# A hybrid decoder layer: the first stage takes its modulation in pieces of both halves, and the last norm moves one tile back

## The chip, the cores and the metric

The kernel runs on one core of one Trainium2 chip. The metric is the device time of one execution in microseconds (us), the median of several executions. The five engines of the core run their own instruction streams: TensorE (PE, with its weight loads as PEld), VectorE (DVE), ScalarE (ACT), GpSimd (POOL) and SyncE (SP), which here only issues DMAs. They meet at semaphores. All data and all arithmetic are float32. On TensorE one float32 product leaves two records in the trace.

## The reference

One layer of a decoder, for a prompt of 512 tokens and for 8 sample tokens (520 rows of 1024 numbers in all). Cut to what matters here:

```
mod   = silu(c) @ w_ada + b_ada                  # c: 1 + 8 rows; w_ada: 1024 x 6144
shift, scale, gate, shift2, scale2, gate2 = split(mod, 6)
h     = layernorm(x) * (1 + scale) + shift       # the scaled tokens
z     = h @ w_in                                 # 2864 columns, for four kinds of mixers
mix   = concat(rwkv(z), nsa(z), dsa(z), conv(z))
x1    = layernorm(alpha * x + gate * (mix @ w_out)) * ln1_g + ln1_b
y     = top-4-of-32 experts (clamped SwiGLU) of x1, modulated by shift2, scale2
out   = layernorm(alpha * x1 + gate2 * y) * ln2_g + ln2_b
```

Two places of it matter: the first (from `c`, `x` and `w_ada` to the first columns of `z`) and the last (the sum with the experts' bias and the last layernorm).

## The kernel before

Every stage is a block of its own with a barrier behind it, and within a block the order on each engine is the order in which the code issues. The first block is `block_front`, the last `block_moe`.

**The first stage** (`block_front`). `w_ada` is cut into NP = 12 pieces of W = 512 columns. The first FIRST = 4 are loaded at once, three into `ada_ring` and the fourth into a piece of `vec` that is free there. Pieces 0 and 1 hold the 1024 columns of the shift, pieces 2 and 3 those of the scale. `ada(j)` (L487) multiplies piece j by the turned silu(c) (`cT`): 8 row tiles k, and in each four column groups of 128 that go to partitions 32c to 32c+31 of one PSUM bank. `evac_ada(j)` (L606) adds the bias, and 1 for the scale, into `mod`. When all four are there, TensorE turns them (L580), so that the features stand on the partitions; one VectorE copy (L631) brings them to `modT`, two operations (L634, L635) scale and shift the 8 sample tokens, and eight (L637, one for each tile of 128 features) scale and shift the prompt tokens in `hT`; each gives `h_ok`.

Before that, VectorE takes mean and variance of the tokens (L618 to L625), TensorE turns them (L572), and ScalarE copies them to `hT` (L428).

The projection then runs over 23 chunks of up to 128 columns of `w_in`. Each is 8 row tiles k times two halves of 260 tokens, that is 16 products, and leaves 32 records at L594. In chunk 0 the tile k waits for `h_ok` k + 1. Behind some of the odd chunks one of the other eight pieces of `w_ada` is multiplied. `w_in` comes in 13 pieces, mostly of 256 columns, the first of 128; the first three are requested ahead of anything else of that ring. The SP queue asks in this order: c, x, the four pieces of `w_ada`, three pieces of `w_in`, small parameters, three more pieces of `w_ada`.

**The end** (`block_moe`). The tiles are taken in the order sample tokens (8 rows), then four prompt tiles (128 rows each). TensorE computes the experts' bias for each: `bias(s)` is two products of 512 columns (L2736), in the order s = 0, then the gate's broadcast (L2744), then s = 2, 3, 1, 4; s = 1 and the broadcast share a pair of banks. `gather_sum(s)` on VectorE waits for that product and for the experts' sum from DRAM, and does three passes (L3067, L3069, L3070). ScalarE then takes the variance (L2801 to L2804), and `norm_rows(s)` does a reciprocal and two passes (L3078 to L3080). The wait in `gather_sum` is

```python
v.wait_ge(y_mm, (1, 4, 4, 4, NR)[s])
```

so that the first prompt tile (s = 1) needs four of the five `bias` products, those of s = 0, 2, 3 and 1.

## Time and profile before

| | |
|---|---|
| median of 3 runs | 1983.83 us (1976.61 to 1986.08) |
| the profiled execution | 1982.49 us |
| its span | 1980.7 us |
| mean granted TensorE clock, 1.0 is full speed | 0.879 |
| PE busy | 1594.0 us, 80% of the span |
| DVE busy | 899.0 us, 45% |
| ACT busy | 246.3 us, 12% |
| POOL busy | 330.8 us, 17% |

The span runs from the first to the last instruction of the core; the execution lasts 1.8 us longer. Busy shares are means over very different stages, so they say little on an edit at the two ends of the kernel. What counts there is which wait ends last, and that is read from the instructions in order of time.

### The profile page before, as it was taken

To read this page: it belongs to the slowest core of one execution; us is meant where nothing else is said; L and a number is where in the kernel's file an instruction comes from. 1 tells how busy PE (TensorE), PEld (TensorE's weight loads), DVE (VectorE), ACT (ScalarE), POOL (GpSimd) and SP (SyncE) were. 2 spreads that over 40 slices of the span, in tenths; PEclk is the share of its full clock that TensorE was granted. 3 is DMA by queue.
4 is the path that set the end of the run, shared out by engine and by line. 5 is a ranking of instruction groups with operands and counts; after the bars stand their busy time and mean duration, and the time that the engine had idled before them with its cause. 6 is when DMAs were issued, how large, how long until landed. Compare 5 with 4: busy or idle time off the path is not lost.

```text
span 1980.7 us, 51944 instructions
## 1 busy us (share of the span) xinstructions
PE 1594.0 (80%) x21022; PEld 1105.1 (56%) x21023; DVE 899.0 (45%) x2277; ACT 246.3 (12%) x642; POOL 330.8 (17%) x573
## 2 busy tenths in 40 slices
PE   4999988797777549779977599789799898988673
PEld 4888788674452324456644366456466565655341
DVE  3254255556876666844422234234344333433226
ACT  1211121054451000100000000000000000000002
POOL 2000000042114000012221122122122222212110
PEclk9999999695687679789998799889899999999885
DMA  9752000326001509389999999999994789998993
GB/s 333 241 191 64 19 34 1 136 104 261 0 1 44 213 1 341 132 338 406 403 406 412 409 398 392 410 408 407 406 403 172 287 327 406 406 406 319 409 402 141
DMA packets 129557, 524.35 MB, mean 265 GB/s; under 512 B 11662, under 2 KB 38211, under 8 KB 94982
## 3 DMA queue, kind: packets, MB, share of 16 engines
q1 hardware_dynamic: 109022, 474.06, 60.2%
q0 software_dynamic: 17520, 48.11, 8.2%
q10 hardware_dynamic: 2944, 1.20, 0.3%
q8 instruction: 49, 0.80, 0.2%
q14 instruction: 22, 0.18, 0.0%
HBM read 502.29 MB, written 23.15 MB: 265 GB/s over the span
## 4 chain that ended last, share of the span: by engine, by line
PE 29%; DMA 15%; SPq 11%; DVE 5%; issue 3%; ACT 0%; DVEq 0%; POOLq 0%
PE ps L2691 18%; DMA wd<-in_moe_wd 12%; PE ps L2704 10%; SPq L2396 7%; SPq L2402 4%; DMA wgu<-in_moe_wgu 1%; DMA h_dram<-wgu 1%; DMA wd<-in_w_out 1%; DVE sg L2878 1%; DVE wgu L3079 0%; DVE wgu L3080 0%; PE ps L2666 0%; DMA xg<-h_dram,rowtok 0%; DVE wgu L3070 0%; DVE wgu L3069 0%
## 5 line engine op out<-in xcount | busy, mean ns | idle before, releaser
L2691 PE MATMUL ps<-wgu,xTm 128*32 128x256 f32 x10112 | 602.9, 396 | 90.7 <-DMA wgu<-in_moe_wgu 86.2
L2691 PEld LDWEIGHTS ps<-wgu,xTm 128*32 128x32 f32 x10112 | 400.6, 115 | 282.7 <-issue 146.8
L3024 DVE STREAM_TRANSPOSE acts<-ps 128x256 f32<-128x256 f32 x158 | 71.1, 450 | 451.6 <-PE ps L2691 451.6
L2704 PE MATMUL ps<-wd,aT 128*32 128x256 f32 x2528 | 165.3, 405 | 82.1 <-issue 44.7
L2704 PEld LDWEIGHTS ps<-wd,aT 128*32 128x32 f32 x2528 | 93.4, 115 | 150.7 <-issue 125.2
L594 PE MATMUL ps<-hT,w_ring 128*128 128x260 f32 (+2 forms) x768 | 174.1, 387 | 2.0 <-DVE hT L637 2.0
L594 PEld LDWEIGHTS ps<-hT,w_ring 128*128 128x128 f32 (+2 forms) x768 | 140.5, 185 | 31.3 <-issue 4.3
L2849 POOL DMA_INDIRECT outbuf<-orow,sidx x79 | 126.5, 1602 | 126.8 <-DVE orow L3050 119.0
L3050 DVE TENSOR_TENSOR orow<-ps,slot_gate 128x256 f32<-128x256 f32 x79 | 33.6, 425 | 195.7 <-PE ps L2704 193.8
L2839 POOL COPY gidx<-rowtok 128x1 int32 (+1 forms) x79 | 14.6, 184 | 643.2 <-DVE xTm L3017 643.2
L2789 ACT ACTIVATE ones<-acts 128x128 f32<-128x128 f32 x79 | 24.5, 310 | 758.9 <-DVE acts L3028 758.9
L2835 POOL DMA_INDIRECT xg<-h_dram,gidx x79 | 80.3, 1017 | 62.2 <-POOL gidx L2839 61.4
L2704 PE MATMUL ps<-mixT,aT 128*32 128x256 f32 x1312 | 79.2, 379 | 1.5 <-issue 1.5
L3026 DVE TENSOR_TENSOR acts<-acts,biasT 128x256 f32<-128x256 f32 x158 | 67.2, 425 | 23.8 <-DVE acts L3024 12.3
L2704 PE MATMUL ps<-room,aT 128*32 128x256 f32 x1216 | 73.5, 379 | 2.3 <-issue 2.3
L972 PE MATMUL ps<-par_buf 128*128 128x128 f32 (+1 forms) x480 | 60.9, 290 | 7.5 <-DVE par_buf L1150 5.5
L972 PEld LDWEIGHTS ps<-par_buf 128*128 128x128 f32 x480 | 58.6, 203 | 9.4 <-DVE par_buf L1150 6.4
L2704 PEld LDWEIGHTS ps<-mixT,aT 128*32 128x32 f32 x1312 | 50.3, 110 | 22.3 <-issue 2.2
L1563 PE MATMUL ps<-dg,Pw 128*128 128x128 f32 x240 | 45.5, 354 | 20.6 <-ACT dg L1621 16.3
L1563 PEld LDWEIGHTS ps<-dg,Pw 128*128 128x128 f32 x240 | 39.6, 253 | 36.3 <-ACT dg L1621 24.0
L2704 PEld LDWEIGHTS ps<-room,aT 128*32 128x32 f32 x1216 | 46.8, 110 | 21.5 <-issue 3.2
L2789 ACT ACTIVATE sg<-acts 128x128 f32<-128x128 f32 x79 | 24.4, 309 | 261.3 <-DVE acts L3028 261.3
(664 smaller groups left out, 1806.7 us busy)
## 6 DMA issues: line engine op xcount, KB each, us to landing
wgu<-in_moe_wgu SPq DMA_DIRECT2D x128, 2048.0 KB, 26.3
wd<-in_moe_wd SPq DMA_DIRECT2D x32, 2048.0 KB, 34.7
room<-in_moe_wd SPq DMA_DIRECT2D x16, 2048.0 KB, 32.2
mixT<-in_moe_wd SPq DMA_DIRECT2D x16, 2048.0 KB, 32.5
ada_ring<-in_w_ada SPq DMA_DIRECT2D x11, 2048.0 KB, 9.4
w_ring<-in_w_in SPq DMA_DIRECT2D x10, 1024.0 KB, 6.0
mixT<-in_x_prompt SPq DMA_DIRECT2D x1, 2048.0 KB
vec<-in_w_ada SPq DMA_DIRECT2D x1, 2048.0 KB, 21.0
```

The source lines that it names most:

```text
L594: mm = pe.matmul(ps[0:w, b + a, 0:HALF], w_ring[:, n % RING_IN, k, i * 128:i * 128 + w], hT[:, k, a * HALF:(a + 1) * HALF], start=(k == 0) ...
L972: m = pe.matmul(ps[:, out_bank, h * w:(h + 1) * w], lhs(h), rhs(h), start=True, stop=True)
L1563: m = pe.matmul(ps[:, 4 + r, k * 128:(k + 1) * 128], P[:, n % 3, r, k * 128:(k + 1) * 128], dg[:, n % 2, r, :], start=True, stop=True)
L2396: sp.dma_start(G["wgu"][b][:, 2 * q:2 * q + 2].rearrange("p k s n -> p k (s n)"), io["moe_wgu"][0, ds(e, 1), q * 256:q * 256 + 256, :] .re ...
L2402: sp.dma_start(G["wd"][b][p].rearrange("p (k n) -> p k n", n=D), io["moe_wd"][0, ds(e, 1), p * 512:p * 512 + 512, :] .rearrange("a (k p) n ...
L2691: m = pe.matmul(ps[32 * c:32 * c + 32, p, 0:256].rearrange("r (s j f) -> r s j f", s=2, j=4), xT[:, k, :], blocks[:, :, p, :, c, :], start ...
L2704: m = pe.matmul(ps[32 * c:32 * c + 32, 6, 0:256], aT[:, k, :], wd[b][k // 4][:, k % 4, 256 * c:256 * c + 256], start=(k == 0), stop=(k == ...
L2789: nc.scalar.activation(sg[p], hx[:, p, 0:4, :], ACT.Sigmoid, scale=1.702).then_inc(sg_ok, 1)
L2835: nc.gpsimd.indirect_dma_start(xg[:], None, h_rows, bass.IndirectOffsetOnAxis(ap=idx, axis=0))\
L2849: nc.gpsimd.indirect_dma_start(y_rows, bass.IndirectOffsetOnAxis(ap=sidx[:, 0:1], axis=0), orow[:], None, compute_op=ALU.add).then_inc(r_s ...
L3024: v.transpose(gs[:, p], ps[:, p, 0:256]).then_inc(gu_ev, 1)
L3026: TT(h, gs[:, p].rearrange("p (a n) -> p a n", a=8), b, ALU.add).then_inc(t_rd, 1)
```

## The change

In the first stage:

- Each of the first four pieces of `w_ada` now holds 256 columns of the shift and the 256 columns of the scale that belong to the same features. It comes in two DMAs, each of 256 columns (rows of 1 KB instead of 2 KB in DRAM). The bias comes in eight DMAs on ScalarE's queue instead of four.
- The SP queue asks for the first piece of `w_in` between pieces 1 and 2 of `w_ada`.
- VectorE adds the bias in two operations on 64 partitions each, the lower without and the upper with the 1.
- TensorE turns each piece by itself (`turn_mod(j)`). Pieces 0 and 1 are turned ahead of chunk 0. Inside chunk 0, ahead of k = 4, it multiplies and turns piece 2, and ahead of k = 6 piece 3. Each turn waits for VectorE's copy of the piece before (`modT_ev`), and VectorE goes through the pieces one by one: bias, copy, sample tokens, two tiles of prompt tokens.

At the end, `norm_rows` of the sample tokens comes behind `gather_sum` of the first prompt tile.

```diff
             def ada_weights(j):
-                if j >= FIRST:
-                    sp.wait_ge(ada_mm, (j - FIRST if j < FIRST + RING else j - RING) + 1)
+                if j < FIRST:
+                    halves_of = io["w_ada"][0, :, 0:2 * D].rearrange("(k p) (h j n) -> j h p k n", p=128, h=2, j=FIRST)[j]
+                    for h in range(2):
+                        sp.dma_start(ada_buffer(j)[:, :, h * W // 2:(h + 1) * W // 2], halves_of[h]).then_inc(ada_in[ada_slot(j)], 16)
+                    return
+                sp.wait_ge(ada_mm, (j - FIRST if j < FIRST + RING else j - RING) + 1)
...
-            for j in range(FIRST):
-                ada_weights(j)
-            for n in range(RING_IN):
+            ada_weights(0)
+            ada_weights(1)
+            in_weights(0)
+            ada_weights(2)
+            ada_weights(3)
+            for n in range(1, RING_IN):
                 in_weights(n)
...
-            for j in range(2, FIRST):
-                ada(j)
-            pe.wait_ge(ada_ev, FIRST)
-            pe.wait_ge(xT_ok, 3)
-            for j in range(FIRST):
-                mm = pe.transpose(ps[:, 4, j * 128:(j + 1) * 128], mod[:, j, :], ident[:])
-            mm.then_inc(modT_mm, 1)
+
+            def turn_mod(j):
+                pe.wait_ge(ada_ev, j + 1)
+                if j >= 1:
+                    pe.wait_ge(modT_ev, j)
+                pe.transpose(ps[:, 4, j * 128:(j + 1) * 128], mod[:, j, :], ident[:]).then_inc(modT_mm, 1)
+
             pe.wait_ge(xT_ok, NT + 1)
+            turn_mod(0)
+            turn_mod(1)
...
                 for k in range(KD):
+                    if j == 0 and k in (4, 6):
+                        ada(k // 2)
+                        turn_mod(k // 2)
                     if j == 0:
                         pe.wait_ge(h_ok, k + 1)
...
+                if j < FIRST:
+                    L(v.scalar_tensor_tensor(mod[0:64, j], ps[0:64, ada_bank(j), 0:128], 0.0, mod[0:64, j], ALU.add, ALU.add))
+                    v.scalar_tensor_tensor(mod[64:128, j], ps[64:128, ada_bank(j), 0:128], 1.0, mod[64:128, j],
+                                           ALU.add, ALU.add).then_inc(ada_ev, 1)
+                    return
...
-            v.wait_ge(b_in, 64)
+            v.wait_ge(b_in, 128)
+            hs = hT[:, :, SEQ:NTOK]
             for j in range(FIRST):
                 evac_ada(j)
-            v.wait_ge(modT_mm, 1)
-            L(v.tensor_copy(modT[:].rearrange("p k r -> p (k r)"), ps[:, 4, :]))
-            v.wait_ge(xT_ok, NT + 1)
...
+                shift, scale = modT[:, 4 * j:4 * j + 2], modT[:, 4 * j + 2:4 * j + 4]
+                v.wait_ge(modT_mm, j + 1)
+                L(v.tensor_copy(modT[:, 4 * j:4 * j + 4].rearrange("p k r -> p (k r)"), ps[:, 4, j * 128:(j + 1) * 128]))
+                v.sem_inc(modT_ev, 1)
+                v.wait_ge(xT_ok, NT + 1)
+                L(v.tensor_tensor(hs[:, 2 * j:2 * j + 2], hs[:, 2 * j:2 * j + 2], scale[:, :, 1:9], ALU.mult))
+                L(v.tensor_tensor(hs[:, 2 * j:2 * j + 2], hs[:, 2 * j:2 * j + 2], shift[:, :, 1:9], ALU.add))
+                for c in range(2):
+                    k = 2 * j + c
+                    v.tensor_scalar(hT[:, k, 0:SEQ], hT[:, k, 0:SEQ], scale[:, c, 0:1], shift[:, c, 0:1],
+                                    ALU.mult, ALU.add).then_inc(h_ok, 1)
...
             v.wait_ge(x1_in, 48)
-            norm_rows(0)
             for s in range(1, NR):
                 gather_sum(s)
-                if s >= 2:
-                    norm_rows(s - 1)
+                norm_rows(s - 1)
             norm_rows(NR - 1)
```

TensorE in the first stage, from the turn of the tokens to the end of chunk 0. The names: `mod` is the modulation, `ada_ring` and `vec` hold pieces of `w_ada`, `hT` the tokens, `w_ring` the weights of the projection. Before:

```order
L572 MATMUL ps<-ident,mixT 128x128 x32
L493 MATMUL ps<-ada_ring,cT 32x128 x32
L493 MATMUL ps<-vec,cT 32x128 x32
L580 MATMUL ps<-ident,mod 128x128 x4
L594 MATMUL ps<-hT,w_ring 128x260 x16
```

In the changed kernel:

```order
L581 MATMUL ps<-ident,mixT 128x128 x32
L589 MATMUL ps<-ident,mod 128x128 x2
L608 MATMUL ps<-hT,w_ring 128x260 x8
L502 MATMUL ps<-ada_ring,cT 32x128 x32
L589 MATMUL ps<-ident,mod 128x128
L608 MATMUL ps<-hT,w_ring 128x260 x4
L502 MATMUL ps<-vec,cT 32x128 x32
L589 MATMUL ps<-ident,mod 128x128
L608 MATMUL ps<-hT,w_ring 128x260 x4
```

The products of pieces 2 and 3 have moved into chunk 0, and the chunk is cut into 8, 4 and 4 products.

VectorE in the same place, from the normalized tokens to the last scaled tile (`zD` holds `modT`). Before:

```order
L625 TENSOR_SCALAR mixT<-mixT,ln_mv,ln_rstd 128x1024 x4
L608 SCALAR_TENSOR_TENSOR mod<-ps,mod 128x128 x4
L631 COPY zD<-ps 128x512
L634 TENSOR_TENSOR hT<-hT,zD 128x8x8
L635 TENSOR_TENSOR hT<-hT,zD 128x8x8
L637 TENSOR_SCALAR hT<-hT,zD 128x512 x8
```

In the changed kernel, of which the six rows behind the first stand four times in all:

```order
L644 TENSOR_SCALAR mixT<-mixT,ln_mv,ln_rstd 128x1024 x4
L622 SCALAR_TENSOR_TENSOR mod<-ps,mod 64x128
L623 SCALAR_TENSOR_TENSOR mod<-ps,mod 64x128
L652 COPY zD<-ps 128x128
L655 TENSOR_TENSOR hT<-hT,zD 128x2x8
L656 TENSOR_TENSOR hT<-hT,zD 128x2x8
L659 TENSOR_SCALAR hT<-hT,zD 128x512 x2
```

The bias of the second piece now stands behind the scaled tokens of the first, and so on.

VectorE at the end of the kernel, from the sum of the sample tokens on (`wgu` is the store that holds tokens, sums and statistics there). Before:

```order
L3067 TENSOR_TENSOR wgu<-wgu,ps 8x1024
L3069 TENSOR_TENSOR wgu<-wgu 8x1024
L3070 SCALAR_TENSOR_TENSOR wgu<-wgu 8x1024
L3078 RECIPROCAL wgu<-wgu 8x1
L3079 SCALAR_TENSOR_TENSOR wgu<-wgu 8x1024
L3080 SCALAR_TENSOR_TENSOR wgu<-wgu 8x1024
L3067 TENSOR_TENSOR wgu<-wgu,ps 128x1024
```

In the changed kernel:

```order
L3089 TENSOR_TENSOR wgu<-wgu,ps 8x1024
L3091 TENSOR_TENSOR wgu<-wgu 8x1024
L3092 SCALAR_TENSOR_TENSOR wgu<-wgu 8x1024
L3089 TENSOR_TENSOR wgu<-wgu,ps 128x1024
L3091 TENSOR_TENSOR wgu<-wgu 128x1024
L3092 SCALAR_TENSOR_TENSOR wgu<-wgu 128x1024
L3100 RECIPROCAL wgu<-wgu 8x1
```

The three rows of the sample tokens' norm have moved behind the sum of the first prompt tile.

## Rows read from the trace of the kernel before

**Rows 1.** The page: busy time by engine, and the chain by engine

```profile
PE 1594.0 (80%) x21022; PEld 1105.1 (56%) x21023; DVE 899.0 (45%) x2277; ACT 246.3 (12%) x642; POOL 330.8 (17%) x573
...
PE 29%; DMA 15%; SPq 11%; DVE 5%; issue 3%; ACT 0%; DVEq 0%; POOLq 0%
```

**Rows 2.** Timeline, first 60 us: start, duration (us), instruction, [idle before and releaser]

```profile
0.79 1.95 ACTq L418 DMA_DIRECT2D mod<-in_b_ada  x4
...
7.02 0.23 DVE L613 COPY cT<-ps 128x72 f32<-128x72 f32 x1 [5.70 <-PE ps L560]
...
18.81 3.64 PE L493 MATMUL ps<-ada_ring,cT 128*32 128x128 f32 x64 [11.89 <-DMA ada_ring<-in_w_ada]
...
24.14 1.95 PE L493 MATMUL ps<-ada_ring,cT 128*32 128x128 f32 x64 [1.69 <-DMA ada_ring<-in_w_ada]
...
27.74 3.77 ACT L428 ACTIVATE hT<-ps 128x1024 f32<-128x1024 f32 x4 [0.80 <-PE ps L572]
...
30.69 1.95 PE L493 MATMUL ps<-ada_ring,cT 128*32 128x128 f32 x64 [0.36 <-DMA ada_ring<-in_w_ada]
...
36.15 3.15 PE L493 MATMUL ps<-vec,cT 128*32 128x128 f32 x64 [3.51 <-DMA vec<-in_w_ada]
...
39.34 0.29 DVE L608 SCALAR_TENSOR_TENSOR mod<-ps,mod 128x128 f32<-128x128 f32 x1 [6.34 <-PE ps L493]
...
40.58 0.69 DVE L631 COPY zD<-ps 128x512 f32<-128x512 f32 x1 [0.94 <-PE ps L580]
...
41.30 0.23 DVE L634 TENSOR_TENSOR hT<-hT,zD 128x64 f32<-128x64 f32 x1
41.56 0.23 DVE L635 TENSOR_TENSOR hT<-hT,zD 128x64 f32<-128x64 f32 x1
41.83 3.74 DVE L637 TENSOR_SCALAR hT<-hT,zD 128x512 f32<-128x512 f32 x8
...
42.52 8.94 PE L594 MATMUL ps<-hT,w_ring 128*128 128x260 f32 x32 [1.98 <-DVE hT L637]
...
52.10 7.28 PE L594 MATMUL ps<-hT,w_ring 128*128 128x260 f32 x32
```

**Rows 3.** The four turns of the modulation on TensorE: durations min/median/max in ns

```profile
L580 PE MATMUL ps<-ident,mod x4: 273/318/478, 39.7 to 40.3; 128*128 128x128 f32 x4
```

**Rows 4.** Stretches: busy time, granted TensorE clock (PEclk), DMA share, GB/s

```profile
core 0: us, PE busy (x) PEld busy (x) DVE busy (x) ACT busy (x) POOL busy (x), PEclk, DMA share, GB/s
...
18.80:24.10 5.30, 3.64 (x64) 3.19 (x64) 4.78 (x11) 0.21 (x1) 0.00 (x0) 1.00 1.04 387
...
33.50:36.50 3.00, 0.35 (x12) 0.35 (x16) 0.00 (x0) 0.00 (x0) 0.00 (x0) 1.00 1.13 323
36.50:41.50 5.00, 3.65 (x64) 2.95 (x56) 1.18 (x3) 0.00 (x0) 0.00 (x0) 0.66 1.10 348
41.50:43.50 2.00, 0.98 (x5) 0.90 (x6) 1.93 (x6) 0.00 (x0) 0.00 (x0) 1.00 0.93 186
...
43.50:46.90 3.40, 3.40 (x10) 2.64 (x9) 2.86 (x8) 0.00 (x0) 0.00 (x0) 0.51 1.03 370
```

**Rows 5.** Stretches, the rest of the first block

```profile
51.50:243.50 192.00, 191.76 (x1354) 154.63 (x1354) 70.80 (x108) 32.30 (x69) 0.75 (x3) 1.00 0.39 126
```

**Rows 6.** Timeline of the end, VectorE

```profile
1938.05 1.22 DVE L3058 COPY wgu<-ps 128x1024 f32<-128x1024 f32 x1 [5.69 <-PE ps L2744]
...
1944.67 0.07 DVE L3070 DVE_READ_ACCUMULATOR wgu<-wgu 8x1 f32 x1
...
1946.74 0.15 DVE L3078 RECIPROCAL wgu<-wgu 8x1 f32<-8x1 f32 x1 [2.00 <-ACT wgu L2804]
...
1949.73 1.22 DVE L3067 TENSOR_TENSOR wgu<-wgu,ps 128x1024 f32<-128x1024 f32 x1 [0.22 <-DVE wgu L3080]
...
1953.81 1.22 DVE L3067 TENSOR_TENSOR wgu<-wgu,ps 128x1024 f32<-128x1024 f32 x1 [0.22 <-DVE wgu L3070]
```

**Rows 7.** Timeline of the end, TensorE

```profile
1934.36 3.65 PE L2744 MATMUL ps<-wgu 1*128 1x512 f32 x4
1937.81 13.85 PE L2736 MATMUL ps<-wgu,GT 32*128 32x512 f32 x16
```

**Rows 8.** The end: bias products (ns), granted clock of a stretch, landing of the sums

```profile
L2736 PE MATMUL ps<-wgu,GT x20: 586/1052/1053, 1932.6 to 1950.6; 32*128 32x512 f32 x16, 32*8 32x512 f32 x4
...
1944.60:1948.30 3.70, 3.70 (x6) 1.56 (x5) 1.63 (x5) 1.74 (x4) 0.00 (x0) 0.50 0.38 155
...
DMA to landing us min/median/max: 4.8/5.9/7.0
```

More of the change, by code:

```diff
@@ L254, in block_front @@
     var_ok, rstd_ok, xh_ok, xT_mm, xT_ok = (sem(n) for n in ("var_ok", "rstd_ok", "xh_ok", "xT_mm", "xT_ok"))
-    modT_mm, h_ok = sem("modT_mm"), sem("h_ok")
+    modT_mm, modT_ev, h_ok = sem("modT_mm"), sem("modT_ev"), sem("h_ok")
     z_mm, z_ev = sem("z_mm"), sem("z_ev")
@@ L417, in _ @@
             for c in range(4):
-                act.dma_start(mod[32 * c:32 * c + 32], bass.AP(io["b_ada"].tensor, 128 * c, [[0, 32], [W, NP], [1, 128]]))\
-                    .then_inc(b_in, 16)
+                act.dma_start(mod[32 * c:32 * c + 32, 0:FIRST], bass.AP(io["b_ada"].tensor, c // 2 * D + c % 2 * 128,
+                                                                       [[0, 32], [W // 2, FIRST], [1, 128]])).then_inc(b_in, 16)
+                act.dma_start(mod[32 * c:32 * c + 32, FIRST:], bass.AP(io["b_ada"].tensor, FIRST * W + 128 * c,
+                                                                      [[0, 32], [W, NP - FIRST], [1, 128]])).then_inc(b_in, 16)
             act.wait_ge(c_in, 32)
@@ L487, in ada @@
             def ada(j):
-                pe.wait_ge(ada_in[ada_slot(j)], 16 * (1 if j < FIRST else (j - FIRST) // RING + 2))
+                pe.wait_ge(ada_in[ada_slot(j)], 16 * (2 if j < FIRST else (j - FIRST) // RING + 3))
                 if j >= 2:
@@ L606, in evac_ada @@
                 v.wait_ge(ada_mm, j + 1)
-                one = 1.0 if (j // 2) in (1, 4) else 0.0
+                if j < FIRST:
[3 more added lines that the diff above has]
+                    return
+                one = 1.0 if j // 2 == 4 else 0.0
                 v.scalar_tensor_tensor(mod[:, j], ps[:, ada_bank(j), 0:128], one, mod[:, j], ALU.add, ALU.add).then_inc(ada_ev, 1)
@@ L626, in _ @@
                                 ALU.subtract, ALU.mult).then_inc(xh_ok, 1)
-            v.wait_ge(b_in, 64)
+            v.wait_ge(b_in, 128)
+            hs = hT[:, :, SEQ:NTOK]
             for j in range(FIRST):
                 evac_ada(j)
-            v.wait_ge(modT_mm, 1)
-            L(v.tensor_copy(modT[:].rearrange("p k r -> p (k r)"), ps[:, 4, :]))
-            v.wait_ge(xT_ok, NT + 1)
-            hs = hT[:, :, SEQ:NTOK]
-            L(v.tensor_tensor(hs, hs, modT[:, KD:2 * KD, 1:9], ALU.mult))
-            L(v.tensor_tensor(hs, hs, modT[:, 0:KD, 1:9], ALU.add))
-            for k in range(KD):
-                v.tensor_scalar(hT[:, k, 0:SEQ], hT[:, k, 0:SEQ], modT[:, KD + k, 0:1], modT[:, k, 0:1],
-                                ALU.mult, ALU.add).then_inc(h_ok, 1)
+                shift, scale = modT[:, 4 * j:4 * j + 2], modT[:, 4 * j + 2:4 * j + 4]
[9 more added lines that the diff above has]
+                                    ALU.mult, ALU.add).then_inc(h_ok, 1)
             TT, TS, STT = v.tensor_tensor, v.tensor_scalar, v.scalar_tensor_tensor
```

## The prediction, made before the changed kernel ran

> **What bounds the kernel now.** The page comes first: TensorE is busy for 80% of the span, but the chain that ended last runs through TensorE, DMA and SP together [rows 1]. No share of that page prices this change, which touches the first 52 us and the last 48. So I read those two stretches in order of time.
>
> In the first stretch look at what releases TensorE. Each of the four pieces of w_ada is multiplied when its DMA lands, at 18.8, 24.1, 30.7 and 36.15 us [rows 2]. That is a DMA bound: 387 GB/s at a DMA share of 1.04 [rows 4]. Behind the last piece stands a chain without cover: product 3.15, bias 0.29, turns, copy 0.69, two short operations, the first scaled tile; chunk 0 begins at 42.52, that is 3.2 us behind the last product (36.15 + 3.15 = 39.30), and ends at 42.52 + 8.94 = 51.46 [rows 2]. From there to 243.5 us TensorE is busy for 191.8 of 192 us at full clock [rows 5]. So whatever moves the end of chunk 0 moves the barrier behind the block, and all that follows, one to one.
>
> In the last stretch VectorE sets the time. It works nearly without a break from 1946.7 us to the end; ahead of that lies one hole of 2.0 us, where the norm of the sample tokens waits for ScalarE's variance [rows 6].
>
> **First stage: the DMAs.** The DMA order and the row length change. A piece of w_ada is 2.10 MB. At 387 GB/s it takes 5.42 us. Between 36.5 and 41.5 us the queues carry mostly pieces of w_in with rows of 1 KB, at 348 GB/s [rows 4]; the four pieces now have such rows, so 6.03 us each, 0.61 more. The first piece of w_in (0.52 MB, rows of 512 bytes), now ahead of pieces 2 and 3, costs them 0.52/0.348 = 1.5 us; at the 323 GB/s of the stretch that mostly holds its loading it is 1.6 [rows 4]. New landings: 19.4, 25.4, 30.7 + 1.8 + 1.5 = 34.0, and 36.15 + 2.4 + 1.5 = 40.1 us. If rows of 1 KB cost nothing, they are 18.8, 24.1, 32.2 and 37.7.
>
> The Trainium skill bears on this ("DMA: Bandwidth & Descriptors", "Why small descriptors are slow (HBM only)"): each packet carries a fixed overhead of about 3 cycles beside one cycle for 32 bytes. An estimate from that page makes rows of 1 KB 4% slower than rows of 2 KB, or 0.2 us a piece; the two rates in the rows lie 11% apart, so the trace shows more than the page's mechanism does, and by the page the stage would come out some 0.4 us earlier.
>
> The eight bias DMAs on ScalarE's queue hold up its silu by some 1.95 us, if four more cost as much as the four do; cT is ready at 7.25 and not needed until 18.8, and the bias is not added before 26 [rows 2]. Nothing.
>
> **First stage: the engines, at full clock.** A product of a piece takes 1.95 us at full clock, a whole chunk 7.28, so one k of it 0.91 [rows 2]. Turning one piece costs about 0.3 us [rows 3]. The copy of 128x128 is a quarter of L631; I take 0.29, as the bias of that size takes (L608). Two halves of the bias: 0.62, since by partitions nothing is saved. Sample tokens: 0.26 twice at most. A scaled tile: 3.74/8 = 0.47 [rows 2].
>
> - Product 1: 25.4 to 27.35, where before it ended at 26.1. The tokens are turned behind it, so ScalarE's last copy, which ended at 27.74 + 3.77 = 31.5, comes at 32.75.
> - Turn 0, copy, sample tokens, two tiles, the bias of piece 1, turn 1: 0.3 + 0.29 + 0.52 + 0.94 + 0.62 + 0.3 = 3.0, with gaps 3.1. All of it is in a row, because turn 1 needs bias 1, and VectorE does that only behind the tiles of piece 0. TensorE stands until 35.85.
> - k 0 to 3: 3.64, to 39.5. The tiles 2 and 3 are ready by 37.7; covered.
> - Product 2 (landed at 34.0): to 41.45. Then bias 0.62, turn 0.3, copy 0.29, sample tokens 0.52, and 0.69 from the start of a scaled tile to the first product (41.83 to 42.52): 2.42, uncovered. To 43.85. k 4 and 5: to 45.7.
> - Product 3 (landed at 40.1): to 47.6. Again 2.42: 50.05. k 6 and 7: to 51.9.
>
> Against 51.46 that is +0.4 us. The change does take the wait for the fourth landing away, but it puts three runs through VectorE (3.1, 2.4, 2.4) where there was one of 3.2, and these eat what it gave.
>
> **First stage: the clock.** In the kernel before, TensorE's granted clock is at half (1.2 GHz) in part of the stretch from 36.5 to 41.5 us, after 3.5 us without work, and in all of that from 43.5 to 46.9, after 2 us of waiting for VectorE [rows 4]. The two cost 3.15 - 1.95 = 1.2 and 8.94 - 7.28 = 1.66 us. With them taken out, chunk 0 would have ended at 48.6. In the changed kernel the waits ahead of products are 3.1, 2.4 and 2.4 us, each longer than the 2 us that stood ahead of the second fall. I take two phases at the old prices, 2.9 us: +3.3 us in all. None gives +0.4; none and free 1 KB rows 0.4 - 1.25 = -0.9; a third phase at the mean price of 1.4 gives +4.7.
>
> **The end.** With the norm of the sample tokens behind it, the sum of the first prompt tile could start at 1944.8, where the hole begins. But it waits for the fourth bias product. The 16 records of L2736 from 1937.81 on start 0.85 us apart; those of tile s = 1 are the ninth to twelfth, so the last starts at 1937.81 + 11 x 0.855 = 1947.2 and ends 1.05 later, at 1948.25 [rows 7, 8]. That such an end is to be trusted shows at L2744: its last record begins as the row of L2736 is 0.85 ahead, at 1936.96, ends at 1938.0, and VectorE's copy begins at 1938.05 [rows 6, 7]. So the sum starts at 1948.3. It takes 4.08 us (1949.73 to 1953.81), the norm of the sample tokens 2.99 (1946.74 to 1949.73) [rows 6]. The next sum starts at 1948.3 + 4.08 + 2.99 = 1955.37 instead of 1953.81: **+1.56 us**, and everything behind it follows in the old order. The hole of 2.0 us becomes one of 3.5. Before, the norm happened to fill the time in which that product was still running. The DMA with the sum, issued at about 1939.3, lands at most 7.0 later, 1946.3 [rows 8], so it isn't what ends last. The other bound: the bias products run at half clock there (0.50 [rows 8]); at full clock the product would be ready by 1943, and the hole would close: -1.9.
>
> **The sum.** 3.3 + 1.6 = +4.9 us on the profiled execution of 1982.49, that is 1987.4. That execution lies 1.3 below the median of the runs, 1983.83; from the median the sum would be 1988.7. I say 1988.
>
> **Rivals.**
> - *The gain arrives, in small.* Rows of 1 KB cost nothing, the clock stays up, and the bias products happen to run at full clock: -0.9 - 1.9 = -2.8, 1981 us from the median. For it: the clock went up again within chunk 0, and products between the waits are more evenly spread now. Against it: 348 GB/s for such rows, and a granted clock of 0.50 where the bias products run [rows 4, 8]. Chance 0.2.
> - *Slower by over 0.5%: the pieces of w_ada come much more slowly.* The place is the four landings. Each request is now two of half the row length, with 512-byte rows between. The threshold is 9.9 us; 4.9 are taken, so the four pieces must lose 5 more than the 2.4 already counted: 8.4 MB in 21.7 + 7.4 = 29.1 us or more, a rate under 288 GB/s. The trace has 186 GB/s between 41.5 and 43.5 us [rows 4], where small parameters pass; at that rate they take 45 us, 23 more, and the kernel 2006 us. Against it: the 1 KB rows of w_in at 348. Chance 0.04.
> - *The change doesn't do what it says*: the wait of product 2 or 3 for its landing stays the last. Product 2 starts at 39.5 against a landing at 34.0, product 3 at 45.7 against 40.1. A landing more than 5.5 us later than worked out would be needed; below that the time doesn't move. It would join the case above.
> - *Faster by over 0.5%* would take 9.9 us. With every wait inside chunk 0 hidden it would start 1.6 us behind ScalarE's last copy at 31.5 (0.3 + 0.29 + 0.52 + 0.47) and hold 7.28 + 3.9 us of products: an end at 44.3, 7.2 earlier, and with 1.9 at the end of the kernel 9.1. So even that stays inside; 0.02 for chance between runs.
>
> **How the numbers follow.** Forecast (between +2 and +7 us) 0.74, gain in small 0.2, slower 0.04, faster 0.02. A measurement of this kernel can't tell less than about 0.5% (9.9 us) from no change, and the three runs alone lie 9.5 us apart; both large cases fall inside it: same 0.94. The range: from 1981 (all terms at their lower ends) less 2 for the spread of a median to 1984 + 4.7 + 1.6 = 1990 plus 3: 1979 to 1993.
>
> **What would show it.** Right: chunk 0 ends within 51.5 and 56 us, in four parts with waits of 2 to 3 us for VectorE's scaled tiles between them; a granted clock of 0.5 in one or two stretches there; the product of piece 1 starts at about 25.4; at the end the first prompt tile's sum waits 3.5 us for L2736's counterpart. Wrong: products 2 or 3 released by a DMA; waits between the parts under 1 us; chunk 0 ending before 50 us; a sum at the end that starts right behind the one before; or a difference that first arises somewhere between 52 and 1930 us, where I count none.

## The result, and the profile after

| | before | after |
|---|---|---|
| median of 11 runs | 1981.78 us (1975.69 to 1986.08) | 1990.34 us (1987.18 to 1996.99) |
| profiled span | 1980.7 us | 1988.6 us |
| mean granted clock | 0.879 | 0.878 |

The ratio is 1.0046, with a 95% interval of 1.0032 to 1.006: the changed kernel is slower by some 9 us, and by no less than 6. The forecast was 4.9 us slower, 1988; time and sign fit, the size is nearly double.

The two spans differ by 7.9 us. Three marks that stand in both traces divide them: the end of chunk 0, the issue of the last expert's store (the last indirect DMA), and the end of the span.

| | before | after | difference |
|---|---|---|---|
| start to end of chunk 0 | 42.52 + 8.94 = 51.46 | 54.20 + 3.59 = 57.79 | +6.3 |
| to the last store's issue | 1932.92 - 51.46 = 1881.46 | 1937.39 - 57.79 = 1879.60 | -1.9 |
| to the end | 1980.7 - 1932.92 = 47.78 | 1988.6 - 1937.39 = 51.21 | +3.4 |

The long middle, in which nothing was changed, will turn out to vary by more than this from one execution to the next. The loss is at the two ends.

Timeline of the changed kernel, first stage, the counterpart of [rows 2]: start, duration in us, instruction, and in brackets the idle time before it and what ended that:

```profile
25.18 1.95 PE L502 MATMUL ps<-ada_ring,cT 128*32 128x128 f32 x64 [2.32 <-DMA ada_ring<-in_w_ada]
...
28.79 3.77 ACT L437 ACTIVATE hT<-ps 128x1024 f32<-128x1024 f32 x4 [0.80 <-PE ps L581]
...
32.61 0.33 PE L589 MATMUL ps<-ident,mod 128*128 128x128 f32 x1 [1.24 <-ACT hT L437]
...
35.42 0.47 PE L589 MATMUL ps<-ident,mod 128*128 128x128 f32 x1 [2.47 <-DVE mod L623]
35.68 5.98 PE L608 MATMUL ps<-hT,w_ring 128*128 128x260 f32 x16
...
41.59 1.95 PE L502 MATMUL ps<-ada_ring,cT 128*32 128x128 f32 x64
...
44.28 0.33 PE L589 MATMUL ps<-ident,mod 128*128 128x128 f32 x1 [0.73 <-DVE mod L623]
...
46.10 2.83 PE L608 MATMUL ps<-hT,w_ring 128*128 128x260 f32 x8 [1.50 <-DVE hT L659]
48.87 2.76 PE L502 MATMUL ps<-vec,cT 128*32 128x128 f32 x64
...
52.37 0.33 PE L589 MATMUL ps<-ident,mod 128*128 128x128 f32 x1 [0.74 <-DVE mod L623]
...
54.20 3.59 PE L608 MATMUL ps<-hT,w_ring 128*128 128x260 f32 x8 [1.49 <-DVE hT L659]
```

No product of pieces 2 and 3 waits for a DMA any more, as the change meant. In the place of that one wait stand three for VectorE, and the parts of chunk 0 are longer than their products need: 5.98 us for k 0 to 3, 2.83 and 3.59 for the two pairs of k, 2.76 for piece 3. Stretches of one microsecond of the same trace show why; the third figure from the right in each line (PEclk) is the granted clock:

```profile
core 0: us, PE busy (x) PEld busy (x) DVE busy (x) ACT busy (x) POOL busy (x), PEclk, DMA share, GB/s
...
34.00:35.00 1.00, 0.00 (x0) 0.00 (x0) 1.00 (x3) 0.00 (x0) 0.00 (x0) 0.50 1.09 347
...
39.00:40.00 1.00, 1.00 (x3) 0.73 (x3) 0.00 (x0) 0.00 (x0) 0.00 (x0) 0.50 1.09 349
...
45.00:46.00 1.00, 0.00 (x0) 0.00 (x0) 0.85 (x4) 0.00 (x0) 0.00 (x0) 1.00 0.83 158
...
48.00:49.00 1.00, 1.00 (x7) 0.34 (x9) 0.00 (x0) 0.00 (x0) 0.00 (x0) 0.50 1.01 369
...
53.00:54.00 1.00, 0.00 (x0) 0.00 (x0) 0.78 (x4) 0.00 (x0) 0.00 (x0) 1.00 1.05 389
54.00:55.00 1.00, 0.81 (x2) 0.71 (x3) 0.97 (x4) 0.00 (x0) 0.00 (x0) 0.50 1.05 387
```

With each of the three waits goes a phase at half clock: the first is there by 34 us, still within the wait, the second by 48 us, the third from 54 us, where the wait ends. At the full-clock figures of the forecast the four parts would be 3.64, 1.82, 1.95 and 1.82, so the phases cost 2.34 + 1.01 + 0.81 + 1.77 = 5.9 us. A pair of k behind such a wait took 2.02 at full clock in other executions (front_only below); with that figure and 3.68 for the four k the phases cost 5.5. 57.8 less 5.5 to 5.9 is 51.9 to 52.3, where the forecast worked out 51.9 at full clock.

At the end of the kernel before, two lines that [rows 6, 7] do not have, the bias product of the sample tokens and the start of their sum:

```profile
1932.56 1.87 PE L2736 MATMUL ps<-wgu,GT 32*8 32x512 f32 x4 [1.14 <-DVEq L3055]
...
1940.91 1.21 DVE L3067 TENSOR_TENSOR wgu<-wgu,ps 8x1024 f32<-8x1024 f32 x1 [1.64 <-DMA wgu<-outbuf]
```

The end of the changed kernel:

```profile
1937.03 3.56 PE L2758 MATMUL ps<-wgu,GT 32*8 32x512 f32 x4 [1.12 <-DVEq L3077]
1937.39 1.58 POOL L2871 DMA_INDIRECT outbuf<-orow,sidx  x1 [11.41 <-DVE orow L3072]
1940.52 3.78 PE L2766 MATMUL ps<-wgu 1*128 1x512 f32 x4
...
1944.09 13.86 PE L2758 MATMUL ps<-wgu,GT 32*128 32x512 f32 x16
1944.33 1.23 DVE L3080 COPY wgu<-ps 128x1024 f32<-128x1024 f32 x1 [7.51 <-PE ps L2766]
1945.82 1.21 DVE L3089 TENSOR_TENSOR wgu<-wgu,ps 8x1024 f32<-8x1024 f32 x1 [0.26 <-DVE wgu L3080]
...
1949.58 0.07 DVE L3092 DVE_READ_ACCUMULATOR wgu<-wgu 8x1 f32 x1
...
1954.64 1.22 DVE L3089 TENSOR_TENSOR wgu<-wgu,ps 128x1024 f32<-128x1024 f32 x1 [4.99 <-PE ps L2758]
...
1961.63 1.22 DVE L3089 TENSOR_TENSOR wgu<-wgu,ps 128x1024 f32<-128x1024 f32 x1 [0.22 <-DVE wgu L3102]
```

The hole of 2.0 us ahead of the norm [rows 6] has become one of 5.0 us ahead of the sum of the first prompt tile, and what ends it is TensorE's bias product. The forecast said 3.5. Two things differ from the trace of before: the bias product of the sample tokens took 3.56 us instead of 1.87, at half clock, and the sample tokens' sum followed VectorE's copy at once, where before it waited another 1.64 us for its DMA. The two hang together: with the slow product that sum starts 8.4 us behind the issue of the last store (1945.82 - 1937.39), which is later than the 8.0 us at which the DMA let it start before (1940.91 - 1932.92). In none of the eight profiles with the slow product does it wait for the DMA, in four of the six with the fast one it does.

### The profile page after: what moved, and what is told of

It reads as the page before. It is cut to its first block, busy times and chain, and to the rows that moved or that the text cites. A ratio compares the mean times of both kernels' runs of the same rounds, so it can differ in the third digit from the quotient of the medians.

```text
span 1988.6 us, 51970 instructions
## 1 busy us (share of the span) xinstructions
PE 1594.3 (80%) x21022; PEld 1099.5 (55%) x21023; DVE 902.0 (45%) x2290; ACT 246.4 (12%) x642; POOL 330.5 (17%) x573
## 4 chain that ended last, share of the span: by engine, by line
PE 30%; DMA 16%; SPq 9%; DVE 5%; issue 3%; DVEq 0%; ACT 0%
PE ps L2713 18%; DMA wd<-in_moe_wd 12%; PE ps L2726 10%; SPq L2418 6%; SPq L2424 3%; DMA wgu<-in_moe_wgu 3%; DMA h_dram<-wgu 1%; PE ps L2758 1%; DMA wgu<-in_ln_b 1%; DVE sg L2900 1%; DVE wgu L3101 0%; DVE wgu L3102 0%; DVE wgu L2938 0%; DVE wgu L2942 0%; PE ps L2688 0%
```

## The experiments

All times are ratios to the kernel before, run on the same chip in between, with 12 executions of each changed kernel; an interval in brackets is the 95% one. The experiments ran on three chips, so they are compared by their ratios. Beside them, from one profile each, the end of chunk 0.

### Which part costs what

*front_only.* The first stage of the change, the end of before:

```diff
             v.wait_ge(x1_in, 48)
+            norm_rows(0)
             for s in range(1, NR):
                 gather_sum(s)
-                norm_rows(s - 1)
+                if s >= 2:
+                    norm_rows(s - 1)
```

> The first stage as in the changed kernel, the end as before. In the profile of the changed kernel chunk 0 ended 6.3 us later than before (57.8 against 51.5). Theory A (the whole of that passes on to the end): chunk 0 ends near 57.8 us again, the end after the sample tokens' sum takes as long as before (33 us to the last instruction of VectorE), and the time is 5 to 7 us above before. Rival B (the first stage's loss is made up later, behind the barrier, and the end alone costs what was measured): chunk 0 ends at 57.8, but the time is within 2 us of before.

Measured: ratio 1.0018 (1.0003 to 1.0034), that is 3.6 us slower (0.6 to 6.7). Chunk 0 ended at 55.4:

```profile
37.19 3.68 PE L608 MATMUL ps<-hT,w_ring 128*128 128x260 f32 x16
40.80 1.95 PE L502 MATMUL ps<-ada_ring,cT 128*32 128x128 f32 x64
...
45.31 3.67 PE L608 MATMUL ps<-hT,w_ring 128*128 128x260 f32 x8 [1.50 <-DVE hT L659]
48.91 1.95 PE L502 MATMUL ps<-vec,cT 128*32 128x128 f32 x64
...
53.42 2.02 PE L608 MATMUL ps<-hT,w_ring 128*128 128x260 f32 x8 [1.49 <-DVE hT L659]
```

The same program as in the changed kernel up to here, and the same waits of 1.5 us, but only one of the parts (3.67 for two k) ran at half clock; ahead of it the product of piece 1 was slow too (3.25 us, under a granted clock that reads 1.00). Where the phases fall changes from one execution to the next, so one profile is a sample, not the size of the effect. The time is under what A expected. Its interval takes in part of A's range (5 to 7 us) and part of B's (within 2 us), so this run does not separate them.

*tail_only.* The first stage of before, the end of the change (of the change's diff only the last part, on `norm_rows`):

> The first stage as before, only the norm of the sample tokens moved behind the sum of the first prompt tile. Theory A: that sum waits for its bias product on TensorE; the hole on VectorE ahead of it is 3.5 us where the bias products begin as in the profile of before, and up to 5 us where the first of them run at half clock too; the time is 1.6 to 3.4 us above before. Rival B (the move saves the 2.0 us for which the norm waited for ScalarE): the sum starts right behind the one of the sample tokens, the time is 2 us below.

Measured: ratio 1.0007 (0.9994 to 1.0021). The time can't tell 1.4 us from none, the trace can:

```profile
1935.38 1.23 DVE L3058 COPY wgu<-ps 128x1024 f32<-128x1024 f32 x1 [5.47 <-PE ps L2744]
...
1936.87 1.21 DVE L3067 TENSOR_TENSOR wgu<-wgu,ps 8x1024 f32<-8x1024 f32 x1 [0.26 <-DVE wgu L3058]
...
1945.68 1.22 DVE L3067 TENSOR_TENSOR wgu<-wgu,ps 128x1024 f32<-128x1024 f32 x1 [4.99 <-PE ps L2736]
```

The same hole of 4.99 us, with the same releaser: A holds, B (a sum right behind the other) does not. The sum starts 10.3 us behind the start of VectorE's copy, here (1945.68 - 1935.38) as in the changed kernel (1954.64 - 1944.33) and in front_only, where the norm lies in between (1953.12 - 1942.82):

```profile
1953.12 1.22 DVE L3089 TENSOR_TENSOR wgu<-wgu,ps 128x1024 f32<-128x1024 f32 x1 [0.22 <-PE ps L2758]
```

So in the old order the norm fits into that time at no cost where the sample tokens' sum doesn't wait for its DMA, and the move takes it out and puts its 2.99 us behind. In the profile of before, where that sum did wait, the 10.3 are 11.7 (1949.73 - 1938.05).

### What makes the first stage late

*front_busy.* front_only, with products that nothing reads in TensorE's waits:

```diff
+            def keep_busy(n):
+                for _ in range(n):
+                    pe.matmul(ps[:, 5, 0:128], ident[:], ones[:], start=True, stop=True)
+
+            pe.wait_ge(xT_ok, 3)
+            keep_busy(4)
             pe.wait_ge(xT_ok, NT + 1)
             turn_mod(0)
+            keep_busy(9)
             turn_mod(1)
...
                         ada(k // 2)
+                        keep_busy(2)
                         turn_mod(k // 2)
+                        keep_busy(6)
```

> As front_only, with products of no use (128 columns, two constants) put into TensorE's waits of the first stage: 4 ahead of the first turn, 9 between turn 0 and turn 1, 2 ahead and 6 behind the turns of pieces 2 and 3. Theory A (the three stretches at half clock, which cost 5.9 us in the profile of the changed kernel, come from TensorE's waits for VectorE): the granted clock stays at 1.0, the parts of chunk 0 take 3.7, 1.8 and 1.8 us, chunk 0 ends at 52 to 53.5 us, and the time is 4 to 6 us below front_only. Rival B (the clock falls there whatever TensorE does, or the waits are what costs): the added products only lengthen the waits, chunk 0 ends at 58 or later, the time is equal to front_only or above.

```profile
25.42 3.58 PE L502 MATMUL ps<-ada_ring,cT 128*32 128x128 f32 x64 [2.32 <-DMA ada_ring<-in_w_ada]
...
37.43 3.68 PE L617 MATMUL ps<-hT,w_ring 128*128 128x260 f32 x16
41.04 1.95 PE L502 MATMUL ps<-ada_ring,cT 128*32 128x128 f32 x64
...
45.55 2.02 PE L617 MATMUL ps<-hT,w_ring 128*128 128x260 f32 x8 [0.16 <-DVE hT L668]
47.51 1.95 PE L502 MATMUL ps<-vec,cT 128*32 128x128 f32 x64
...
52.02 2.02 PE L617 MATMUL ps<-hT,w_ring 128*128 128x260 f32 x8 [0.15 <-DVE hT L668]
```

Every part from 37 us on ran at full speed. Chunk 0 ended at 54.0, a bit above the expected 52 to 53.5, because the product of piece 1, ahead of all the filled waits, took 3.58 instead of 1.95. Ratio 1.0007 (0.9992 to 1.0021). In its one profile A's mechanism stands. The gain in time over front_only (its point at 1.0018) is 2 us instead of the expected 4 to 6, and not resolved.

*old_busy.* The same on the kernel before, 12 useless products between pieces 2 and 3 and 7 behind the turns:

```diff
-            for j in range(2, FIRST):
-                ada(j)
...
+            ada(2)
+            pe.wait_ge(xT_ok, 3)
+            keep_busy(12)
+            ada(3)
             pe.wait_ge(ada_ev, FIRST)
-            pe.wait_ge(xT_ok, 3)
...
             mm.then_inc(modT_mm, 1)
+            keep_busy(7)
```

> The kernel before with products of no use in TensorE's waits: 12 between the products of pieces 2 and 3, 7 behind the turns. Theory A (the half clock in the first stage comes from TensorE's waits): the granted clock stays at 1.0 from 31 us on, piece 3 takes 1.95 us and chunk 0 7.3 (8.9 in the profile of before), chunk 0 ends near 49 us, 1.5 to 2.5 below before. Rival B (the clock falls there anyway): chunk 0 takes 8.9 us again and ends at 51 or later.

```profile
31.79 1.95 PE L493 MATMUL ps<-ada_ring,cT 128*32 128x128 f32 x64
33.67 2.94 PE L577 MATMUL ps<-ones,ident 128*128 128x128 f32 x24
...
36.55 1.95 PE L493 MATMUL ps<-vec,cT 128*32 128x128 f32 x64
...
41.55 7.25 PE L600 MATMUL ps<-hT,w_ring 128*128 128x260 f32 x32 [0.41 <-DVE hT L643]
```

7.25 us for chunk 0 against 8.94 [rows 2]; it ended at 48.8. That is A's profile. The 1.5 to 2.5 us that A expected in the time are not resolved: ratio 0.9996 (0.9976 to 1.0015).

*rows_1k.* The kernel before, each of the first four pieces in two DMAs of 256 columns:

```diff
+                if j < FIRST:
+                    for h in range(2):
+                        a = j * W + h * W // 2
+                        sp.dma_start(ada_buffer(j)[:, :, h * W // 2:(h + 1) * W // 2], io["w_ada"][0, :, a:a + W // 2]
+                                     .rearrange("(k p) n -> p k n", p=128)).then_inc(ada_in[ada_slot(j)], 16)
+                    return
...
```

> The kernel before with each of the first four pieces of w_ada in two DMAs of 256 columns (rows of 1 KB), nothing else changed. By the forecast's rate of 348 GB/s each piece takes 0.61 us longer, so the product of piece 3 begins 2.4 us later, near 38.5 instead of 36.1 (36.2 to 36.5 in the other profiles with that first stage). If rows of 1 KB cost nothing, it begins at 36.1 to 36.5, and if the page's packet overhead is all there is, near 37.1.

```profile
19.71 3.64 PE L499 MATMUL ps<-ada_ring,cT 128*32 128x128 f32 x64 [12.74 <-DMA ada_ring<-in_w_ada]
...
38.72 3.64 PE L499 MATMUL ps<-vec,cT 128*32 128x128 f32 x64 [4.11 <-DMA vec<-in_w_ada]
```

The stretch from 19 to 24 us moved 349 GB/s, where [rows 4] has 387:

```profile
19.00:24.00 5.00, 3.64 (x64) 3.21 (x64) 4.48 (x10) 0.21 (x1) 0.00 (x0) 1.00 1.09 349
```

Piece 3 began at 38.7, as the forecast's rate had it (38.5). The four pieces now cost 2.2 to 2.6 us more. By the packet overhead that the Trainium skill states ("DMA: Bandwidth & Descriptors", "Why small descriptors are slow (HBM only)") piece 3 would have begun at an estimated 37.1; the trace shows a larger loss. This is a single execution. Halving the rows here also halved the DMAs, from 2 MB to 1 MB, but the size alone is not it: at the end of the kernel before, two DMAs of 1 MB with rows of 4 KB (L2588) moved 414 to 430 GB/s between 1942 and 1945 us.

*in_early.* The kernel before, with the first piece of w_in requested between pieces 1 and 2:

```diff
-            for j in range(FIRST):
-                ada_weights(j)
-            for n in range(RING_IN):
+            ada_weights(0)
+            ada_weights(1)
+            in_weights(0)
+            ada_weights(2)
+            ada_weights(3)
+            for n in range(1, RING_IN):
                 in_weights(n)
```

> The kernel before with only the first piece of w_in requested between pieces 1 and 2 of w_ada. By the forecast's 1.5 us for that piece the products of pieces 2 and 3 begin 1.5 us later, piece 3 near 37.6 to 38 instead of 36.1 to 36.5. If it cost nothing, it would begin at 36.1 to 36.5.

```profile
38.14 2.93 PE L496 MATMUL ps<-vec,cT 128*32 128x128 f32 x64 [2.21 <-DMA vec<-in_w_ada]
```

1.6 to 2.0 us later than in the profiles with that first stage; the forecast took 1.5. Also one execution.

### Mending both places

*tail_bias.* tail_only, with the bias product of the first prompt tile third:

```diff
-                v.wait_ge(y_mm, (1, 4, 4, 4, NR)[s])
+                v.wait_ge(y_mm, (1, 3, 3, 4, NR)[s])
...
             bias(2)
-            bias(3)
             pe.wait_ge(y_rd, 1)
             bias(1)
+            bias(3)
```

> As tail_only, and TensorE makes the bias product of the first prompt tile third instead of fourth among the tiles (order s = 0, 2, 1, 3, 4), with the wait of its sum at three products. Theory A (the sum waits for that product and nothing else): it is ready 3.4 us earlier, the hole on VectorE shrinks from 3.5 (or 5) us to under 1.7, and the time is 3.4 us below tail_only, 0 to 2 below before. Rival B (it waits for the DMA of the experts' sum, or for something else): the hole stays, and the time is equal to tail_only.

```profile
1944.87 1.21 DVE L3067 TENSOR_TENSOR wgu<-wgu,ps 8x1024 f32<-8x1024 f32 x1 [0.26 <-DVE wgu L3058]
...
1950.27 1.22 DVE L3067 TENSOR_TENSOR wgu<-wgu,ps 128x1024 f32<-128x1024 f32 x1 [1.57 <-PE ps L2736]
```

The hole shrank from 4.99 to 1.57 us, by the 3.42 that one tile's bias takes. Theory A. Ratio 0.9992 (0.9975 to 1.0008), 3 us under tail_only by the points, as expected, with intervals that overlap.

*front_mixed.* front_only with another order inside the stage:

```diff
-                if j >= 1:
-                    pe.wait_ge(modT_ev, j)
+                if j >= 2:
+                    pe.wait_ge(modT_ev, j - 1)
...
                     if j == 0 and k in (4, 6):
-                        ada(k // 2)
                         turn_mod(k // 2)
+                    if j == 0 and k in (2, 4):
+                        ada(k // 2 + 1)
...
+            evac_ada(0)
+            evac_ada(1)
             for j in range(FIRST):
-                evac_ada(j)
+                if j >= 2:
+                    evac_ada(j)
...
-                v.wait_ge(modT_mm, j + 1)
-                L(v.tensor_copy(modT[:, 4 * j:4 * j + 4].rearrange("p k r -> p (k r)"), ps[:, 4, j * 128:(j + 1) * 128]))
-                v.sem_inc(modT_ev, 1)
+                if j != 1:
+                    n = 2 if j == 0 else 1
+                    v.wait_ge(modT_mm, j + n)
+                    L(v.tensor_copy(modT[:, 4 * j:4 * (j + n)].rearrange("p k r -> p (k r)"), ps[:, 4, j * 128:(j + n) * 128]))
+                    v.sem_inc(modT_ev, 1)
```

> As front_only, with the order within the first stage mended: the bias of pieces 0 and 1 is added ahead of the first copy, both are turned and copied together, piece 2 is multiplied ahead of k = 2 and turned ahead of k = 4, piece 3 is multiplied ahead of k = 4 and turned ahead of k = 6. Theory A (the uncovered runs through VectorE, 2.5 + 2.2 + 2.2 us of waits in front_only, are what makes the new first stage late, themselves and by the clock that falls behind them): TensorE's waits inside chunk 0 fall under 1.5 us each, chunk 0 ends at 48 to 51 us, and the time is 5 to 7 us below front_only, 0 to 3 below before. Rival B (rows of 1 KB and the earlier piece of w_in make it late): the pieces of w_ada end what TensorE waits for, chunk 0 ends at 53 or later, the time stays within 2 us of front_only.

Ratio 0.9989 (0.9974 to 1.0005). The only waits for VectorE left are 1.7 us ahead of k = 0 and 1.5 ahead of k = 6, and no piece from 2 on waits for a DMA, so rival B does not hold. But chunk 0 ended at 54.1, outside A's 48 to 51, for two reasons in that execution: piece 1 landed 1.1 to 1.6 us later than in the other profiles with this order of DMAs (26.8 against 25.2 to 25.6), and the first half was slow (3.53 us for piece 1, and at half clock 3.81 for k 0 and 1, 2.92 for piece 2).

*both_mended* is front_mixed with the end of tail_bias; *mended_again* is the same program once more, on another chip.

> front_mixed with the end of tail_bias (the sample tokens' norm moved, and the bias product of the first prompt tile third). Theory A: chunk 0 ends at 48 to 51 us, the hole on VectorE at the end is 1.6 us, and the time is 2 to 4 us below before. Rival B: the two gains do not show in the time, which is within 1 us of before or above.

> both_mended once more, for its interval. In the profiles its first stage ended at 48.3 us where the clock stayed up (the kernel before: 50.2 to 51.5) and at 54.1 where it fell (front_mixed), and its end is up to 1.6 us shorter from the store of the last expert on. Theory A: 1 to 4 us below before, ratio 0.998 to 0.9995. Rival B: no difference.

Ratios 0.9987 (0.9972 to 1.0002) and 1.0004 (0.9989 to 1.0019). Chunk 0 ended at 48.3 and at 52.8. From the first of the two profiles:

```profile
34.92 1.99 PE L609 MATMUL ps<-hT,w_ring 128*128 128x260 f32 x8 [1.72 <-DVE hT L665]
...
36.84 1.96 PE L502 MATMUL ps<-ada_ring,cT 128*32 128x128 f32 x64
38.72 2.02 PE L609 MATMUL ps<-hT,w_ring 128*128 128x260 f32 x8
...
46.29 2.02 PE L609 MATMUL ps<-hT,w_ring 128*128 128x260 f32 x8 [1.50 <-DVE hT L665]
```

The 4.5 us between the two ends of chunk 0 arose ahead of it. In mended_again the granted clock reads 1.00 all the way, and yet the product of piece 1 and the turn of the tokens took 3.64 and 5.88 us, against 1.96 and 3.71 in both_mended:

```profile
25.64 3.64 PE L502 MATMUL ps<-ada_ring,cT 128*32 128x128 f32 x64 [2.33 <-DMA ada_ring<-in_w_ada]
...
30.16 5.88 PE L581 MATMUL ps<-ident,mixT 128*128 128x128 f32 x32
```

The loss of the change is gone: 1.0032 to 1.006 for it against at most 1.0019 here. The gain on the kernel before that the first of these runs seemed to show did not come again.

*new_best* adds useless products to both_mended (4, 6 and 5, in the waits ahead of turn 0, k = 0 and k = 6); *old_best* is old_busy with the end of tail_bias.

> both_mended with products of no use in TensorE's waits of the first stage: 4 ahead of the first turn, 6 behind the turns of pieces 0 and 1, 5 behind the turn of piece 3. Theory A: the granted clock stays at 1.0 from 32 us on, k 0 and 1 take 2.0 us and piece 2 1.95, chunk 0 ends at 48.5 to 50.5 us in every case, and the time is 0 to 3 us below both_mended. Rival B: the clock falls as in front_mixed, chunk 0 ends at 53 or later.

> The first stage of before (whole rows of 2 KB, all four pieces turned at once) with products of no use in its waits, and the end of tail_bias. Theory A: chunk 0 ends near 49 us, the hole at the end is at most 1.6 us, and the time is 2 to 4 us below before, equal to both_mended within 1.5 us: taking the modulation piece by piece then earns nothing that a filled wait does not. Rival B (working piece by piece is worth its own gain): both_mended or new_best is 3 us or more below old_best.

Ratios 0.9996 (0.998 to 1.0011) and 0.999 (0.9976 to 1.0003). Chunk 0 ended at 50.1 and 48.7, the clock stayed at 1.0 from 32 to 51 us in both. So the first stage piece by piece ended at best (both_mended) 0.4 us earlier than the old one with its waits filled (48.3 against 48.7, one profile each), and by the ratios neither both_mended nor new_best lies 3 us below old_best: rival B of old_best finds no support, while the 2 to 4 us that its theory A expected below before are not resolved. No version here is shown to beat the kernel before.

### The three parts in all profiles

From each profile, in us, as in the first table (end of chunk 0; from there to the issue of the last store; from there to the end), and in the fourth column how long the sample tokens' bias product took:

```
kernel         chunk 0 end    middle      end    bias product
before            51.5        1881.5     47.8      1.87
tail_only         50.4        1880.1     49.1      1.87
tail_bias         50.2        1886.3     47.8      3.57
old_busy          48.8        1880.0     48.2      3.57
old_best          48.7        1884.6     46.1      1.87
rows_1k           55.9        1876.3     48.3      3.57
in_early          53.4        1876.4     48.2      3.57
after             57.8        1879.6     51.2      3.56
front_only        55.4        1880.4     48.3      3.57
front_busy        54.0        1879.0     48.3      3.57
front_mixed       54.1        1884.2     48.3      3.57
both_mended       48.3        1877.9     46.0      1.87
mended_again      52.8        1874.8     46.1      1.87
new_best          50.1        1885.7     46.0      1.87
```

The middle is the same program in all of them and takes 1874.8 to 1886.3 us. That is where the runs differ by over 10 us. TensorE's busy time in it lies between 1536.3 us (mended_again, the shortest) and 1550.7 (new_best, 11 us longer) for the same records, so part of the variation is in how fast TensorE goes; why was not followed further. The end falls into three groups, each with the bias product fast and slow: 47.8 and 48.2 to 48.3 in the old order, 49.1 and 51.2 with the norm moved, 46.0 to 46.1 and 47.8 with the bias product third as well. So where the bias product is slow the moved norm costs 2.9 us (51.2 against 48.3), the 2.99 of the norm.

The old first stage, untouched, ended at 50.2 to 51.5, the changed one at 55.4 and 57.8. One difference between the two does not show in the waits. In the old order pieces 2 and 3 still have to land, so a slow product of piece 1 is made up: it took 3.50 us in tail_only and 3.07 in tail_bias, against 1.95 in before, and chunk 0 ended at 50.4, 50.2 and 51.5. In the changed order nothing stands between it and chunk 0: in the same program piece 1 and the turn of the tokens put the end from 48.3 (both_mended) to 52.8 (mended_again). Of the seven profiles with the new order piece 1 was slow in five (3.25 to 3.64 us), but not in that of the changed kernel (1.95), so this price is not in its 6.3 us.

## Why the prediction was right in sign and half in size

- **The landings** held. 19.2 and 25.2 us against 19.4 and 25.4, the rate 348 GB/s as taken; rows_1k and in_early show the two terms by themselves, 2.2 to 2.6 against 2.4 and 1.6 to 2.0 against 1.5. The landings of pieces 2 and 3 can't be read off, since nothing waited for them. The overhead from the Trainium skill ("DMA: Bandwidth & Descriptors", "Why small descriptors are slow (HBM only)") would have made the pieces too fast; by it, an estimate of two pieces 0.4 us faster each, the forecast's stage would have come out 0.8 us earlier, and not 0.4 as it says.
- **The chain at full clock** held: 35.7 for the first product of chunk 0 (forecast 35.85), and 51.9 to 52.3 for its end (forecast 51.9), once the price of the half clock is taken off.
- **The clock** is the term that was mis-sized. The step took two phases at the old prices, 2.9 us, though it named three waits that were each longer than the one ahead of the old second phase. The profile has three, for 5.5 to 5.9 us; even the forecast's case with a third phase allowed only 4.3. So chunk 0 ended at 57.8, outside the 51.5 to 56 us that the forecast gave as its sign. The old prices were also those of a chunk whose second half had recovered; the new waits cut chunk 0 into parts so short that a phase can cover a whole part. In the four profiles with filled waits (front_busy, old_busy, new_best, old_best) the granted clock reads 1.00 from 32 us to the end of chunk 0; of the ten without, eight have half clock in that stretch, all but both_mended and mended_again. For the first stage of before that is five of five against none of two; for that of the changed kernel it rests on two profiles against one. In front_only there was one phase instead of three, so 5.9 is the price in one execution; the ratio of front_only allows 0.6 to 6.7 us for the whole stage.
- **The end**: the mechanism was right and shown by tail_only and tail_bias. The size, 1.56, was mis-sized: it was read from a trace in which the sum of the sample tokens waited 1.64 us for a DMA, which left the norm partly uncovered already. In the changed kernel's profile no such wait stood there, because the slow bias product delayed the copy beyond the landing, and the move costs the norm's full 2.99. The price of the move is 49.1 - 47.8 = 1.3 us with that product fast and 51.2 - 48.3 = 2.9 with it slow; what sets its clock lies ahead of it and was not looked into. The hole was forecast at 3.5 us and is 5.0: the 1.5 us between are the DMA wait that fell away.
- **The middle** was counted as nothing. Its mean is 1880.2 us in the seven profiles with a new first stage and 1880.7 in the seven with the old one, so nothing in it is seen to go with the change. But its spread (11.5 us over the 14 profiles) hides effects of this size in any single run: the two parts measured apart gave +3.6 and +1.4 us, both together +9. The intervals just allow that these are the same; whether the parts also act on each other stays open.
- **Luck.** The time is nearer to the forecast (1990.3 against 1988) than the difference is (+8.6 by the medians against +4.9), because the forecast started from a median of three, 1983.8, that lay 2.0 above the later one. In the profiles the two ends lost 9.7 us, and the middle gave 1.9 back.
- **The rivals.** The gain in small did not arrive. The much slower landings did not either. The chance of slower by over 0.5% was put at 0.04 on that one mechanism; the point came to 0.46%, at the border, by the clock and the norm together. A rival with both terms at their upper ends (4.7 or more, and 3) should have had a chance of its own. Nor did the forecast count that a slow product of piece 1 now reaches chunk 0 (1.3 to 1.7 us, and up to 4.5 with the turn of the tokens).

## What to carry to other kernels

Splitting a step so that its first half can start early pays only if the hand-overs between engines that it multiplies are themselves covered; here one run of 3.2 us through VectorE became three of 2.6 to 3.1, and the wait for a DMA that they replaced was 3.5. That wait had a use as well: it took up whatever the products ahead of it had lost. Before moving work out of a hole in an engine's time, ask what ends the hole for the work behind it: the norm stood in time that the next sum had to wait for anyway. And read the size of such a term from more than one trace, since a wait for a DMA, which only some executions have, had hidden half of it.

## What the runs showed of the hardware

- TensorE's granted clock fell to half (1.2 GHz) in or behind waits of 1.5 to 2.5 us, each with a turn and a shorter wait ahead of it, but not every time: the same wait of 1.5 us ahead of the same products was followed by 3.67 us for a pair of k and by 2.02 in one execution (front_only), by 2.83 and 3.59 in another (the changed kernel); the wait of 2.47 ahead of k = 0 by half clock in the second, and not in the first.
- Early in a span the clock column does not account for what a product takes. In the changed kernel the first piece's product took 3.64 us and the next 1.95, both under 1.00; in front_mixed piece 1 took 3.53 there too. Only new_best shows half clock so early (26 to 29 us), with 3.35 for piece 1. Whether the others ran at half clock unseen or lost the time otherwise, no run tells; the duration of a known form is the surer sign.
- DMAs with rows of 1 KB in DRAM ran at 348 to 349 GB/s, with rows of 2 KB at 385 to 388, both with a DMA share above 1.0 (all 16 engines busy); two with rows of 4 KB ran at 414 to 430.
- Useless products of 128 columns cost 0.12 us a record, 0.24 each. With 15, 19, 19 and 29 of them (new_best, old_busy, old_best, front_busy) the clock stayed up from 32 us to the end of chunk 0. The steps behind them came as soon as without them: k = 0 started 2.16 us behind turn 0 in new_best as in both_mended, and chunk 0 5.00 us behind piece 3 in old_busy as in tail_only.
